# A ring of twelve half weight slots in place of six slots of pairs, in a two-layer hybrid decoder trunk

## The chip, the cores and the metric

The kernel runs on all 8 cores of one Trainium2 chip. Each core computes one of the 8 sequences of the batch; the cores don't speak to each other. The time is that of the slowest core, in device microseconds. Before the change the median of 3 runs is 1724.76 us (1724.57 to 1726.42).

## The reference, cut to what matters

Each of 2 layers does, on x of 2048 tokens by 1024 channels:

```
h = rmsnorm(x);  z = h @ w_in                     # 1024 -> 3072, 24 blocks of 128 columns
y = [ RG-LRU(z), HGRN2 in chunks of 64(z), gated short conv(z) ]   # each with a head norm
x = x + y @ w_out                                 # 1024 -> 1024
g, u = split(causal_conv3(rmsnorm(x) @ w_up))     # 1024 -> 2 x 2816
x = x + (silu(g) * u) @ w_down                    # 2816 -> 1024
x = x + sigmoid(x @ w_gate) * (p @ w_proj)        # 1024 -> 1024, 256 -> 1024
```

and a last rmsnorm follows. Weights and x are float32 in memory.

## The kernel before, in words

Channels lie on the partitions. A core works on tiles of 512 tokens, 4 tiles in each of 2 layers, 8 in all (t = 0 to 7). x stays in SBUF; the weights don't fit, so every tile loads all of its layer's weights again, through a ring of slots `wbf`. POOL issues these loads, and they turn float32 into bf16 on the way.

Five programs stand side by side, one for each of TensorE, ScalarE (ACT), VectorE (DVE), GpSimd (POOL) and SyncE (SP). What TensorE, ACT and DVE do, and in which order, is written out by hand in three strings (`PE_SEQ`, `ACT_SEQ`, `DVE_SEQ`, lines 62 to 96): each letter is one step of a kind, and the n-th letter of a kind is the n-th step of it. So the work of neighbouring tiles is mixed: while DVE and ACT do the mixer of tile t+1, TensorE does blocks of the feed-forward part of tile t. On TensorE the steps that read loaded weights are:

- I, 24 per tile: one block of 128 columns of the input projection, 8 matmuls of 512 columns (three blocks, with v, are 32 of 128). Bank accM.
- O, 8 per tile: one block of the output projection, 8 matmuls. Bank accM.
- U, 22 per tile: the up half and the gate half of one block, 8 + 8 matmuls. Banks accF and po.
- D, 16 per tile: half of the down projection's sum for one output block, 11 matmuls. Bank accF.
- g (PG), 8 per tile: one block of the PLE gate, 8 matmuls. Bank accF.

One load brings 2048 columns of bf16 for 128 partitions: two I blocks, two O blocks, the two halves of one U, or two PG blocks; a D half is 1408 columns and takes a slot of its own. `weights_of` (line 155) says which step waits for which load, and from it follows `STREAM`, the order of the loads, 464 in all. The second I, O or PG step of a pair finds its weights with `held` (line 376), without a wait. `w_read` (line 334) says which matmul group must be done before a slot is filled again: for I, O and PG it is the group of the second block.

`pool_program` (line 1061) goes through STREAM: for load qi it waits until load qi - 6 has been read, then issues. Two things stand between: the gate weights once in a layer, and, after PG block 0 or its pair, a wait until the tile's last down block is done, since p and the projection (w_pp) are laid into `a_buf`, which the down projection reads. SP loads x and stores the result.

Of the kernel before, what the change touches and what calls it, by code (L numbers as in the profile page):

```python
# [11 lines left out]
D = 1024  # L12
# [10 lines left out]
WSLOT = 2048  # L23
NTL = DEPTH * NT
NW = 6
# [16 lines left out]
G_PP = 58  # L42
GN = [2048] * 38 + [1408] * 16 + [2048] * 5
# [19 lines left out]
mIIIIIIIIIGIGGIIIIIIIIIIIIIImtttSqNSPINSXPhXNXhIhIIrIIIOOOOOOOOIIfGIGGIIIIUUUIIUIIUUUIUIUIUUIUIIUUUUUUUUUUDmDD  # L63
DDDtStNSDqtDDPDINSDPXXhNXhIhDDIIDrDDIOOIOOIOOOIgOgGIfgggGIgGgIIppIppgpIpIUUpUIpIIUUUUIUIIUUUIUUIIUUUUUUUUUDmDD
DDtSDDtNStDqNPDDXSDhPDXNDXhDIIhIDrDIOIIIOOOOOOIIgOgGfggIIGggGggpIpUpIppUIpppIUIUUIUIUUUIIIUIUUIIUUUUUUUUUUDmDD
DDtSDqtDNtSDPDNDXSDPXDIhIDNhDXIhDrDIOOOIOIOOOIIIgOgGIgfIgGggggpGppIIpppIIUUpUpIIUIUUUIIUUIUIIIUUUUUUUUUUUUDmDD
DDStDtDtqNSDPDNDXXSINDPDhDIXhDhDrDIIOIOIOIOOOOIOIggGgIfpgIGggggGIppIpppIIpIpUUUUIUUIUUUIUUIIUUIIIUUUUUUUUUDmDD
DDSDqtDStNDPNtDDSIXXIPDNDIhIhXDhDrDIOOODIOOIOOIOIggGIgggGfgpIggGIppIpppIIpIUpUUUUIUIUUUIIUUUIIIIUUUUUUUUUUDmDD
DDStDDqDtNtSDPIDNSXPDXDhIINhXIDhDrDDOOIIOOOOIOIOIggGpIggGgggGgIfppIIpppIIIpUUUpIUUIUUUUIUUUIUUIUIUUUUUIIUUDDDD
DtSDqDzSNDtDPNtDzSDDXDhNPXhXDhrDDOOOOOOOOggfggggppppggppppUUUUUUUUUUUUUUUUUUUUUUDDDDDDDDDzDDDDDDDggppppggggppp  # L70
# [3 lines left out]
mmmmmmmmnddIIIuIdduuaIIIgIggIqdIIldIIIlIIIeIIIlemmmImmmmmenqIkkkshxxxxxIxbbhjdhjjIIwIrrrrIuffffffuufIfIgIggiIU  # L74
UIIVIIUVUVIUVUIVUIVUVVUUVIIUVIUIVmmmVUImUVUVUmVqVUUVmmUVUVmUVlUaVVlenleeqIkkskxxxxxxbbIhhjhIjjwIIrrrrIHHHfuHHf
HHffuHffIffpgIuppipgIppgIpIpUUIIIIVUVUVUVIIUVVUUVVUIUVVIUUVIUqVVmImmmUmUVmUIVUVmUVUVImUVUVlUVVlaelnekekqksxxhx
xxxbbhjjhIIjwIrrrrIHHfHHIHHHuffffuffIHIfppigpIuIpgpppgpUUIIIVIUVUVIUVIVUUVIIUVIIUVVUUVIqVIamUmUVUVUVmmUVUVmUVm
mUVIUVUVUVmVllenleqekskkhxxxxxxbbhIjjIhwIjrrrrHHIHHffHfuHIHfuHIuIpgffpffIpiIpppgppgIUIUIIIVUVIUVUVUVUVUVIIVIUV
UIUVmUVmmVUUVUVmmImVUUVIUVmIUVmUVUVlUVVlaelenqekkqksxxxxxxbbhhIjjhwIjrrrrIIHHHIHffHufffHfHIfHIpgfppIiuIppupgpp
gIIUIUVUqIVVUIUVIUVVUIVUUVUVUVUIVIIUVIVmmUUVImmUVUmVqUVmmUVUVImUVlUVVleelneskkxakxxxxxbbhIhIIjjhwIjrrrrIffuHfH  # L80
fHHHfHIHfHIpfpfupIgpupiIpgppgIIUUVUIIVUVIUVVUIVUUVUVIqVIIUUVIVIUmVUmmUVImVmUUVUmVmUVUVmIUVUVlUVVlelenakeqskxxk
xxxxbbIhhjIhwjIjIrrrrHfHHHIfHHHuffufHffIIpIpgppfgppuppgiIIIUIUIVUVUVIVUVUUVUVqUVUIVUVIIUVUVUVUIVUqVIUIVVUVUUyI
VIVUUaVVlleleyyeykyysyyzyyxyyykxyxxkyxxbyzbhhjjhwjrrrrHfHffHHfHHHfHffpfpippppppUyUVUVUVUVUVVUUVUVUVUVUVUVUVUVU
VUVUVUVUVUVUVyyyyVyyyzHHHHHHHHppyyppyppyyyppyyz
"""
DVE_SEQ = """
dhhhhhhhhccddddcvvsdddgskigdkgkhhhphhphhhRyypRmnnnoaaavbvbbOcOOcOOOcOOffffffffUUVUVUVUVsUVUVUVVUUVUsVUiVVUUVUV
UVVUVUVUVUVUUVVgDgkgkDhhhpkhpDhhhyhyRDpRDmannnoaDaDbbbcOcvOODOvOOcOOsfffffPPPPfPPffUPsPUVVUiUVVUUVUVUVUVUVVUUV
UVVUVUVUVUVUVUVUVUUVVgDgkgkDpkDhphhhDhRyyphhhDRmnnanoDaabbbOcvvDcOOOOODOOscffffffffPPPPUPPPPUVsVUUViVUUVUVUVVU
VUUVVUVUVUVUVUVUVUVUVUUVUVVgDgkgkpDkDhhphhhRyDhhypRhDmnDnnoaDaabbbOcDOOcvOOOOvcOsffffffPPPfPfPPUPUPsVUVUVUVUVU  # L90
# [64 lines left out]
def weights_of(kind, s):  # L155

    if kind == "I" and s % 2 == 0:
        return [G_IN(s // 2)]
    if kind == "O" and s % 2 == 0:
        return [G_OUT(s // 2)]  # L160
    if kind == "U":
        return [G_UP(s)]
    if kind == "D":
        return [G_DN(s // 2, s % 2)]
    if kind == "PG" and s % 2 == 0:
        return [G_PG(s // 2)]
    return []
# [6 lines left out]
def _build():  # L174
# [159 lines left out]
    def w_read(qi):  # L334
        t, g = STREAM[qi]
        if g < 12:
            return s_mg, MGI[t, "I", 2 * g + 1]
        if g < 16:
            return s_mg, MGI[t, "O", 2 * (g - 12) + 1]
        if g < 38:  # L340
            return s_fg, FGI[t, "U", 2 * (g - 16) + 1]
        if g < 54:
            n, hf = (g - 38) // 2, (g - 38) % 2
            return (s_fg, FGI[t, "D", n]) if hf == 1 else (s_dnh, KC * t + n + 1)
        return s_fg, FGI[t, "PG", 2 * (g - 54) + 1]
# [11 lines left out]
    def pe_program():  # L357
# [18 lines left out]
        def held(t, g):  # L376
            return wbf[QI[t, g] % NW]

# [108 lines left out]
        def O(t, n):  # L487
            w = weights(t, G_OUT(n // 2)) if n % 2 == 0 else held(t, G_OUT(n // 2))
            wv = w[:, 0:2048].rearrange("p (k n) -> p k n", k=8)
            pst = take(MBANK[t, "O", n], s_xw, 8 * t + n + 1)  # L490
            for a, k in enumerate((6, 7, 3, 4, 5, 0, 1, 2)):
                if n == 0:
                    if a < 2:
                        e.wait_ge(s_ysc, 2 * t + a + 1)
                    elif a < 5:
                        e.wait_ge(s_yhg, 3 * t + a - 1)
                    else:
                        e.wait_ge(s_yrg, 3 * t + a - 4)
                y = cb[:, k - 6, :] if k >= 6 else y6[:, k, :]
                i_ = mm(pst[:], wv[:, k, 128 * (n % 2):128 * (n % 2) + 128], y, a == 0, a == KC - 1)  # L500
# [21 lines left out]
        def Dn(t, s):  # L522
            n, hf = s // 2, s % 2
            wv = weights(t, G_DN(n, hf))[:, 0:1408].rearrange("p (k n) -> p k n", k=11)
# [3 lines left out]
            for k in range(11):  # L528
                j = 11 * hf + k
                if n == 0:  # L530
                    e.wait_ge(s_a, FC * t + j + 1)
                i_ = mm(bank[b][:], wv[:, k, :], a_buf[:, j, :], j == 0, j == FC - 1)
            i_.then_inc(s_fg if hf == 1 else s_dnh, 1)

        def PG(t, n):
            w = weights(t, G_PG(n // 2)) if n % 2 == 0 else held(t, G_PG(n // 2))
            wv = w[:, 0:2048].rearrange("p (k n) -> p k n", k=8)
            pst = take(FBANK[t, "PG", n], s_pgt, 8 * t + n + 1)
            for k in range(KC):
                if n == 0:  # L540
                    e.wait_ge(s_hyP, 8 * t + k + 1)
                i_ = mm(pst[:], wv[:, k, 128 * (n % 2):128 * (n % 2) + 128], a_buf[:, 8 + k, :], k == 0, k == KC - 1)
# [518 lines left out]
    def pool_program():  # L1061
# [9 lines left out]
        for qi, (t, g) in enumerate(STREAM):  # L1071
# [5 lines left out]
            if t % NT == 0 and g == G_IN(2):  # L1077
# [88 lines left out]
def _pack_weights(inp, l):  # L1166
# [8 lines left out]
    out = [rows(np.concatenate([w_in[:, 128 * n:128 * n + 128] for n in IO[2 * g:2 * g + 2]], axis=1)) for g in range(12)]
    out += [rows(w_out[:, 256 * g:256 * g + 256]) for g in range(4)]
    out += [np.concatenate([rows(w_up[:, h * DFF + 128 * j:h * DFF + 128 * j + 128]) for h in range(2)], axis=1)
            for j in range(FC)]
    out += [rows(w_dn[1408 * hf:1408 * hf + 1408, 128 * n:128 * n + 128]) for n in range(KC) for hf in range(2)]
    out += [rows(w_pg[:, 256 * g:256 * g + 256]) for g in range(4)]  # L1180
# [27 lines left out]
```

## Time and profile before

| what | value |
|---|---|
| median of the runs | 1724.76 us |
| the profiled execution | 1723.56 us |
| its span on the slowest core (core 2) | 1722.2 us |
| spans of the 8 cores | 1699.6 to 1722.2 us |
| TensorE busy on core 2 | 1621.7 us, 8840 matmuls recorded |
| DVE, ACT, POOL busy | 1275.1, 1083.9, 258.4 us |
| moved by DMA on core 2 | 247.96 MB in 79881 packets |
| weight load of 512 KB (as bf16), issue to landing | median 10.2 us, 336 of them |
| weight load of 352 KB, issue to landing | median 5.9 us, 128 of them |

The span goes from the first to the last instruction of a core, and the execution's own time is 1.4 us more. All views below are of core 2 unless a group says otherwise. Bytes are those written in SBUF; a weight load reads twice as many. The line of DMA in tenths gives the mean busy share of 16 DMA engines in 40 equal slices of the window.

### The profile page before, as it was taken

The page shows a single profiled execution, that of the slowest core. Times are in us where ns is not written, and L with a number is a line of the kernel's source. Part 1 is how long each engine was busy: PE and PEld are TensorE (multiplying, and loading weights), DVE is VectorE, ACT ScalarE, POOL GpSimd, SP SyncE. Part 2 cuts the span into 40 slices and gives each one's busy share as a digit, 9 for nine tenths or more (in the row PEclk, how much of TensorE's full clock was granted, in tenths as well). Part 3 has the DMA queues.
Part 4 walks back from the last instruction along what each step waited for, and adds up shares of the span by engine and source line. Part 5 has one row for each costly group of instructions (what it writes and reads, how often), then busy time and mean ns, then how long its engine had stood idle before and what let it go on. Part 6 is the DMA issues. An engine that isn't in the chain of part 4 may idle for free.

```text
span 1722.2 us, 27493 instructions; the slowest of 8 cores (1699.6 to 1722.2 us)
## 1 busy us (share of the span) xinstructions
PE 1621.7 (94%) x8840; PEld 759.6 (44%) x9008; DVE 1275.1 (74%) x2231; ACT 1083.9 (63%) x2051; POOL 258.4 (15%) x486
## 2 busy tenths in 40 slices
PE   5879999999999999999998999999999999999996
PEld 2434444444444444444444444444444444444442
DVE  4475897577985879758895688948798388878944
ACT  3857685555765675655765578656676566855724
POOL 1001111111111111111111111111111111111110
PEclk9879999999999999999999999999999999999998
DMA  9938999978979997988969888888987978999985
GB/s 175 157 86 134 149 148 161 161 121 134 154 119 155 155 160 122 137 148 141 159 97 159 149 134 146 134 142 150 160 126 116 172 133 150 147 182 165 146 134 141
DMA packets 79881, 247.96 MB, mean 144 GB/s; under 512 B 8448, under 2 KB 11136, under 8 KB 79744
## 3 DMA queue, kind: packets, MB, share of 16 engines
q0 software_dynamic: 70432, 229.01, 82.8%
q1 hardware_dynamic: 9312, 17.18, 3.3%
q8 instruction: 79, 1.29, 0.3%
q14 instruction: 58, 0.48, 0.1%
HBM read 466.76 MB, written 8.39 MB: 276 GB/s over the span
## 4 chain that ended last, share of the span: by engine, by line
PE 70%; DMA 11%; DVE 9%; ACT 5%; issue 4%; POOL 0%; SPq 0%; DVEq 0%; ACTq 0%; POOLq 0%
PE ps_accF L362 33%; PE ps_accM L362 21%; PE ps_po L362 16%; DMA sb_wbf<-w 11%; DVE sb_fbuf L815 5%; ACT sb_fbuf L569 2%; ACT L569 1%; DVE sb_x_res L815 1%; DMA sb_x_res<-x 0%; DVE sb_a_buf L812 0%; ACT sb_hyM L569 0%; DVE sb_rI L812 0%; ACT sb_rA L569 0%; DVE sb_rU L982 0%; DVE sb_fbuf L819 0%
## 5 line engine op out<-in xcount | busy, mean ns | idle before, releaser
L815 DVE SCALAR_TENSOR_TENSOR sb_fbuf<-sb_fbuf,sb_par 128x512 bf16<-128x512 bf16 x704 | 481.7, 747 | 64.5 <-ACT sb_fbuf L569 64.1
L1076 POOL DMA_DIRECT2D sb_wbf<-w x464 | 247.2, 535 | 1417.6 <-PE ps_accM L362 601.3
L362 PE MATMUL ps_accF<-sb_a_buf,sb_wbf 128*128 128x512 bf16 x1864 | 435.8, 382 | 23.5 <-DMA sb_wbf<-w 9.1
L362 PE MATMUL ps_accM<-sb_hyM,sb_wbf 128*128 128x512 bf16 x1314 | 313.3, 385 | 15.1 <-DMA sb_wbf<-w 11.6
L362 PE MATMUL ps_po<-sb_hyF,sb_wbf 128*128 128x512 bf16 x1381 | 317.6, 380 | 6.0 <-DMA sb_wbf<-w 4.6
L362 PE MATMUL ps_accF<-sb_hyF,sb_wbf 128*128 128x512 bf16 x1378 | 315.7, 379 | 3.3 <-DMA sb_wbf<-w 1.8
L362 PEld LDWEIGHTS ps_accF<-sb_a_buf,sb_wbf 128*128 128x128 bf16 x1920 | 184.2, 98 | 247.2 <-issue 38.4
L362 PEld LDWEIGHTS ps_po<-sb_hyF,sb_wbf 128*128 128x128 bf16 x1408 | 137.8, 98 | 172.1 <-issue 8.5
L362 PEld LDWEIGHTS ps_accF<-sb_hyF,sb_wbf 128*128 128x128 bf16 x1408 | 137.0, 98 | 168.1 <-issue 6.1
L362 PEld LDWEIGHTS ps_accM<-sb_hyM,sb_wbf 128*128 128x128 bf16 x1344 | 131.9, 99 | 176.2 <-issue 27.7
L569 ACT ACTIVATE sb_fbuf<-ps_accF 128x512 bf16<-128x512 f32 x176 | 98.9, 592 | 84.2 <-PE ps_accF L362 83.8
L569 ACT ACTIVATE sb_fbuf<-sb_fbuf 128x512 bf16<-128x512 bf16 x176 | 110.3, 627 | 65.0 <-DVE sb_fbuf L815 63.5
L569 ACT ACTIVATE sb_fbuf<-ps_po 128x512 bf16<-128x512 f32 x176 | 99.0, 591 | 42.0 <-PE ps_po L362 41.4
L569 ACT ACT_TABLE_LOAD x84 | 107.8, 1283 | 8.4 <-PE ps_po L362 5.9
L362 PE MATMUL ps_accM<-sb_kk,sb_wbf 128*128 128x512 bf16 x376 | 92.6, 379 | 1.4 <-DVE sb_kk L815 0.9
L819 DVE TENSOR_SCALAR sb_fbuf<-sb_fbuf,sb_par 128x512 bf16<-128x512 bf16 x176 | 61.8, 351 | 37.7 <-ACT sb_fbuf L569 33.6
L812 DVE TENSOR_TENSOR sb_a_buf<-sb_fbuf 128x512 bf16<-128x512 bf16 x176 | 72.3, 421 | 23.5 <-ACT sb_fbuf L569 17.7
L812 DVE TENSOR_TENSOR sb_x_res<-sb_x_res,ps_accF 128x512 f32<-128x512 f32 x96 | 65.3, 681 | 28.7 <-PE ps_accF L362 27.6
L569 ACT ACTIVATE sb_fbuf<-ps_accF,sb_par 128x512 bf16<-128x512 f32 x88 | 60.5, 687 | 24.4 <-DVE sb_a_buf L812 23.9
L815 DVE SCALAR_TENSOR_TENSOR sb_hyF<-sb_x_res,sb_par,sb_kdT 128x512 bf16<-128x512 f32 x64 | 44.2, 746 | 42.1 <-ACT sb_kdT L569 42.1
L812 DVE TENSOR_TENSOR ps_accF<-sb_a_buf,ps_accF 128x512 f32<-128x512 bf16 x32 | 22.2, 692 | 71.7 <-PE ps_accF L362 71.7
L812 DVE TENSOR_TENSOR sb_x_res<-sb_x_res,ps_accM 128x512 f32<-128x512 f32 x64 | 43.1, 684 | 42.6 <-PE ps_accM L362 42.6
(126 smaller groups left out, 1694.1 us busy)
## 6 DMA issues: line engine op xcount, KB each, us to landing
sb_wbf<-w POOLq DMA_DIRECT2D x336, 512.0 KB, 10.2
sb_wbf<-w POOLq DMA_DIRECT2D x128, 352.0 KB, 5.9
out<-sb_x_res SPq DMA_DIRECT2D x32, 256.0 KB, 7.8
sb_x_res<-x SPq DMA_DIRECT2D x3, 2048.0 KB, 18.5
sb_a_buf<-w POOLq DMA_DIRECT2D x8, 512.0 KB, 15.4
sb_x_res<-x SPq DMA_DIRECT2D x8, 256.0 KB, 7.6
sb_a_buf<-p POOLq DMA_DIRECT2D x8, 256.0 KB, 12.8
sb_wgt<-w_gates POOLq DMA_DIRECT2D x2, 192.0 KB, 12.3
```

The costliest lines, as they stand in the source:

```text
L362: return e.matmul(out, lhsT, rhs, start=start, stop=stop, skip_group_check=skip)
L569: return e.activation(out=out, in_=in_, func=func, **kw)
L812: return e.tensor_tensor(out=out, in0=in0, in1=in1, op=op)
L815: return e.scalar_tensor_tensor(out=out, in0=in0, scalar=scalar, in1=in1, op0=op0, op1=op1)
L819: return e.tensor_scalar(out=out, in0=in0, scalar1=s1, scalar2=None, op0=op0)
L1076: e.dma_start(out=wbf[sl][:, 0:n], in_=src).then_inc(s_wld[sl], 16)
```

## The change

- WSLOT is 1024 and NW is 12: twelve slots of half the width, the same bytes.
- I, O and PG load one block each, U two loads of one block (the up block first), and each D half two loads, of 6 and 5 blocks of 128 rows (768 and 640 columns). There are 928 loads.
- Each step waits for each of its loads; `held` is gone. `w_read` names each block's own group. The down steps raise s_dnh after each quarter but the last.
- The packing of the weights in memory follows; the gate weights are loaded after I block 5.
- The three strings are made anew. They hold the same letters as often.

```
-WSLOT = 2048
+WSLOT = 1024
-NW = 6
+NW = 12
-def G_IN(g): return g
-def G_OUT(g): return 12 + g
-def G_UP(j): return 16 + j
-def G_DN(n, hf): return 38 + 2 * n + hf
-def G_PG(g): return 54 + g
+def G_IN(p): return p
+def G_OUT(n): return 24 + n
+def G_UP(j, a): return 32 + 2 * j + a
+def G_DN(n, q): return 76 + 4 * n + q
+def G_PG(n): return 108 + n
+DN_AT = [0, 6, 11, 17, 22]
+GN = [1024] * 76 + [768, 640, 768, 640] * 8 + [1024] * 8 + [2048]
...
 PE_SEQ = """
...
-DtSDqDzSNDtDPNtDzSDDXDhNPXhXDhrDDOOOOOOOOggfggggppppggppppUUUUUUUUUUUUUUUUUUUUUUDDDDDDDDDzDDDDDDDggppppggggppp
-ggpz
+DtSDqDzSNDtDPDtNzSDXDXhPDhNXDhrDDOOOOOOOgOgfggggppppggppppUUUUUUUUUUUUUUUUUUUUUUDDDDDDDzDDDDDDDDDgpggpppgggppp
+ggpz
...
 def weights_of(kind, s):
-    if kind == "I" and s % 2 == 0:
-        return [G_IN(s // 2)]
+    if kind == "I":
+        return [G_IN(s)]
...
     if kind == "U":
-        return [G_UP(s)]
+        return [G_UP(s, 0), G_UP(s, 1)]
     if kind == "D":
-        return [G_DN(s // 2, s % 2)]
+        return [G_DN(s // 2, 2 * (s % 2)), G_DN(s // 2, 2 * (s % 2) + 1)]
...
     def w_read(qi):
         t, g = STREAM[qi]
-        if g < 12:
-            return s_mg, MGI[t, "I", 2 * g + 1]
+        if g < 24:
+            return s_mg, MGI[t, "I", g]
...
-            n, hf = (g - 38) // 2, (g - 38) % 2
-            return (s_fg, FGI[t, "D", n]) if hf == 1 else (s_dnh, KC * t + n + 1)
+            n, q = (g - 76) // 4, (g - 76) % 4
+            return (s_fg, FGI[t, "D", n]) if q == 3 else (s_dnh, 3 * (KC * t + n) + q + 1)
...
         def U(t, j):
-            w = weights(t, G_UP(j))
             for a, half in enumerate((1, 0)):
-                wv = w[:, 1024 * half:1024 * half + 1024].rearrange("p (k n) -> p k n", k=8)
+                wv = weights(t, G_UP(j, a))[:, 0:1024].rearrange("p (k n) -> p k n", k=8)
...
-            for k in range(11):
-                j = 11 * hf + k
-                if n == 0:
-                    e.wait_ge(s_a, FC * t + j + 1)
-                i_ = mm(bank[b][:], wv[:, k, :], a_buf[:, j, :], j == 0, j == FC - 1)
-            i_.then_inc(s_fg if hf == 1 else s_dnh, 1)
+            for q in (2 * hf, 2 * hf + 1):
+                lo, hi = DN_AT[q], DN_AT[q + 1]
+                wv = weights(t, G_DN(n, q))[:, 0:128 * (hi - lo)].rearrange("p (k n) -> p k n", k=hi - lo)
+                for j in range(lo, hi):
+                    if n == 0:
+                        e.wait_ge(s_a, FC * t + j + 1)
+                    i_ = mm(bank[b][:], wv[:, j - lo, :], a_buf[:, j, :], j == 0, j == FC - 1)
+                i_.then_inc(s_fg if q == 3 else s_dnh, 1)
...
-            if t % NT == 0 and g == G_IN(2):
+            if t % NT == 0 and g == G_IN(5):
                 gate_weights(l)
```

## Rows read from the trace of the kernel before

**Rows 1.** The page: busy time, share of the span, instructions; and the chain by engine.
```profile
PE 1621.7 (94%) x8840; PEld 759.6 (44%) x9008; DVE 1275.1 (74%) x2231; ACT 1083.9 (63%) x2051; POOL 258.4 (15%) x486
...
PE 70%; DMA 11%; DVE 9%; ACT 5%; issue 4%; POOL 0%; SPq 0%; DVEq 0%; ACTq 0%; POOLq 0%
```

**Rows 2.** All cores: span and mean granted TensorE clock.
```profile
core 0: 1700.7 us, clock 0.984
...
core 2: 1722.2 us, clock 0.982
```

**Rows 3.** Waits of TensorE, 45 to 1640 us: total us, times, longest us.
```profile
PE ps_accF L362 <- DMA sb_wbf<-w: 10.3, 9, 2.5
PE ps_po L362 <- DMA sb_wbf<-w: 4.6, 3, 2.9
PE ps_accM L362 <- DMA sb_wbf<-w: 3.9, 5, 0.9
```

**Rows 4.** Waits of TensorE, 0 to 45 us.
```profile
PE ps_accM L362 <- DMA sb_wbf<-w: 8.6, 3, 5.3
```

**Rows 5.** Waits of TensorE on core 0, the whole run.
```profile
PE ps_accM L362 <- DMA sb_wbf<-w: 4.8, 3, 3.5
...
PE ps_accF L362 <- DMA sb_wbf<-w: 3.1, 4, 1.2
```

**Rows 6.** Waits of POOL, the whole run.
```profile
POOL sb_wbf L1076 <- PE ps_accM L362: 601.3, 108, 34.3
POOL sb_wbf L1076 <- PE ps_accF L362: 554.4, 191, 10.7
```

**Rows 7.** Timeline, 355 to 400 us: start, us, what, [idle before, releaser].
```profile
368.26 1.59 POOL L1076 DMA_DIRECT2D sb_wbf<-w  x3 [14.15 <-PE ps_po L362]
...
391.00 5.30 PE L362 MATMUL ps_po<-sb_hyF,sb_wbf 128*128 128x512 bf16 x16 [2.91 <-DMA sb_wbf<-w]
```

**Rows 8.** DMA engines in tenths, 355 to 400 us.
```profile
DMA  9999995100000659999999999989999999999999
```

**Rows 9.** Chain of waits: start, us, what (an up step; two down halves).
```profile
355.20 3.45 PE ps_accF L362 x16
...
266.13 4.75 PE ps_accF L362 x22
```

**Rows 10.** The page, DMA queues: packets, MB, share of 16 engines.
```profile
q0 software_dynamic: 70432, 229.01, 82.8%
q1 hardware_dynamic: 9312, 17.18, 3.3%
```

**Rows 11.** The page, costliest groups: POOL's weight loads.
```profile
L1076 POOL DMA_DIRECT2D sb_wbf<-w x464 | 247.2, 535 | 1417.6 <-PE ps_accM L362 601.3
```

**Rows 12.** DMA, 1690 to 1722 us: 40 slices; weights.
```profile
GB/s 215 210 205 225 200 230 210 200 225 200 220 118 0 0 0 0 0 0 0 0 0 0 0 0 0 0 0 233 95 0 0 49 374 318 338 364 389 397 369 36
...
q0 software_dynamic: 540, 1.95, 30.5%
```

**Rows 13.** DMA, 89 to 96 us: x alone.
```profile
q1 hardware_dynamic: 1040, 2.10, 87.1%
```

**Rows 14.** DMA, 20 to 45 us: weights (q0) and x (q1).
```profile
q0 software_dynamic: 968, 3.20, 78.5%
q1 hardware_dynamic: 688, 1.41, 22.9%
```

**Rows 15.** DMA, 1576 to 1620 us: up loads, each alone.
```profile
q0 software_dynamic: 1839, 6.69, 94.2%
```

**Rows 16.** DMA, 1642 to 1682 us: down loads.
```profile
q0 software_dynamic: 1736, 4.50, 77.4%
```

**Rows 17.** DMA, 372 to 397 us: loads behind each other.
```profile
DMA packets 1075, 3.96 MB, mean 158 GB/s; under 512 B 112, under 2 KB 112, under 8 KB 1073
```

**Rows 18.** Timeline of the end.
```profile
1686.63 1.61 POOL L1076 DMA_DIRECT2D sb_wbf<-w  x3
...
1695.47 7.07 PE L362 MATMUL ps_accF<-sb_a_buf,sb_wbf 128*128 128x512 bf16 x32 [0.53 <-DMA sb_wbf<-w]
```

More of the change, by code:

```diff
@@ L73 @@
 ACT_SEQ = """
[L74 to L83, printed above, removed]
@@ L85 @@
+VUVUVUVUVUVUVyyyyVyyyzHHHHHHHHpypppyyppyyppyyyz
 """
 DVE_SEQ = """
[L87 to L90, printed above, removed]
@@ L96 @@
+UUVUVUVUVUVUVUVUsVUVUVUVUVUVVUVUVUVUVUVUVUUVVgDgkkgpDkhDhhhhyyphhhRDpmRnnnDoaDaabbbcOOcOvODODOvOOPcPfPffPPPfff
+ffPUUPVUVUVUsVUVUVVUVUVUVUVUVUUVUVUVUVUsiVVUUVVUUVVDggkkgDpkDyypzzDzzzzzRzpDzzzmnnzRnoDaaazzbbDbOOODOzzOOOOfff
+fffffPPPPPPPPUUVUVUVUVUVVUVUVUVUVUVUVUVUVUVUVUVUVUVUVUUVVDDDDzDzzzzzDzDDPPPPPPzPPzzzzzzzz
 """
@@ L155, in weights_of @@
 def weights_of(kind, s):
-    if kind == "I" and s % 2 == 0:
-        return [G_IN(s // 2)]
-    if kind == "O" and s % 2 == 0:
-        return [G_OUT(s // 2)]
+    if kind == "I":
+        return [G_IN(s)]
+    if kind == "O":
+        return [G_OUT(s)]
     if kind == "U":
-        return [G_UP(s)]
+        return [G_UP(s, 0), G_UP(s, 1)]
     if kind == "D":
-        return [G_DN(s // 2, s % 2)]
-    if kind == "PG" and s % 2 == 0:
-        return [G_PG(s // 2)]
+        return [G_DN(s // 2, 2 * (s % 2)), G_DN(s // 2, 2 * (s % 2) + 1)]
+    if kind == "PG":
+        return [G_PG(s)]
     return []
@@ L335, in w_read @@
         t, g = STREAM[qi]
-        if g < 12:
-            return s_mg, MGI[t, "I", 2 * g + 1]
[L338 to L342, printed above, removed]
-            n, hf = (g - 38) // 2, (g - 38) % 2
-            return (s_fg, FGI[t, "D", n]) if hf == 1 else (s_dnh, KC * t + n + 1)
-        return s_fg, FGI[t, "PG", 2 * (g - 54) + 1]
+        if g < 24:
+            return s_mg, MGI[t, "I", g]
+        if g < 32:
+            return s_mg, MGI[t, "O", g - 24]
+        if g < 76:
+            return s_fg, FGI[t, "U", g - 32]
+        if g < 108:
+            n, q = (g - 76) // 4, (g - 76) % 4
+            return (s_fg, FGI[t, "D", n]) if q == 3 else (s_dnh, 3 * (KC * t + n) + q + 1)
+        return s_fg, FGI[t, "PG", g - 108]
     def ev(t, n):
@@ L374, in weights @@
             return wbf[qi % NW]
-        def held(t, g):
-            return wbf[QI[t, g] % NW]
         def MN(t, s):
@@ L1173, in rows @@
         return w.reshape(-1, 128, w.shape[1]).transpose(1, 0, 2).reshape(128, -1)
[L1175 to L1180, printed above, removed]
+    out = [rows(w_in[:, 128 * n:128 * n + 128]) for n in IO]
+    out += [rows(w_out[:, 128 * n:128 * n + 128]) for n in range(KC)]
+    out += [rows(w_up[:, h * DFF + 128 * j:h * DFF + 128 * j + 128]) for j in range(FC) for h in (1, 0)]
+    out += [rows(w_dn[128 * DN_AT[q]:128 * DN_AT[q + 1], 128 * n:128 * n + 128]) for n in range(KC) for q in range(4)]
+    out += [rows(w_pg[:, 128 * n:128 * n + 128]) for n in range(KC)]
     out += [rows(w_pp)]
```

59 lines of the change are left out of this document (32 added, 27 removed).

## The prediction

> **What bounds the kernel now.** I read the page first: TensorE is busy 94% of the span, and the chain that ended last is 70% TensorE and 11% weight loads [rows 1]. So the kernel is a stream of matmuls, and a gain must come out of TensorE's idle time. The view of all cores came next. The cores fall into two groups: four end near 1700 us and four near 1720 us, here core 0 and core 2 [rows 2]. The same program with the same data sizes runs on both, so I compared their waits. In the body of core 2, from 45 to 1640 us, TensorE waits for weight loads 10.3 + 4.6 + 3.9 = 18.8 us, in 17 places [rows 3]; core 0 waits 4.8 + 3.1 = 7.9 us in its whole run [rows 5], core 2 with its start [rows 4] 27 us and more. The difference of some 20 us is nearly that of the spans, 21.5 us. The slowest core is what is timed, so weight loads that are late on the slow cores are what can be won.
>
> **Why the loads are late.** Every load is issued by POOL in ring order, and POOL waits until TensorE has left the slot six loads back. The wait on an accF group (the up and down projections, one step per slot) averages 554.4/191 = 2.9 us; on an accM group (input and output projections, two steps per slot) 601.3/108 = 5.6 us [rows 6]. One place shows the difference. Before its load at 368.3 POOL had waited 14.15 us for one slot [rows 7]: the slot's first block was used, its second only several steps later, up and other steps lying between. The DMA engines ran dry meanwhile: five slices of 0, in a window where each slice is 1.1 us [rows 8]. Then three loads leave at once, the queue is behind, and TensorE stands 2.91 us at 391.0 with smaller waits ahead of it [rows 7]. The other waits of the body mostly follow such a hold of an I, O or PG pair. It isn't a lack of slots on average: an up step takes 3.45 us for 16 matmuls and two down halves 4.75 us for 22 [rows 9], so a slot of 1 MB in memory (0.52 MB as bf16) is needed every 3.45 us, 152 GB/s of bf16 written.
>
> **The change, part by part.**
>
> *Slots of one block.* The ring holds the same bytes (12 x 1024 against 6 x 2048 columns), but no slot waits for a second step. A load can leave as soon as one block of 8 matmuls (1.73 us) is done. Where POOL now waits 14 us in rows 7, it would wait about one block at a time, and the engines stay fed. I take the 18.8 us of the body as gone but for 2 us, which I leave for the places where p and the PLE projection are loaded in between: -16.8 us. Bounds: 0 (the late loads are only late elsewhere) and -18.8.
>
> *Start.* TensorE waits 8.6 us for its first loads [rows 4], while x is still loading beside them. Half a load can be used half a load earlier, which is at most 1.7 us for one that arrives in 3.45; the six or so loads of this stretch cost more as twelve (below, 0.3 us each). I take 0, between -1.7 and +1.8.
>
> *Twice as many loads.* Issue: 464 more at 535 ns [rows 11] are 248 us of POOL, which waits 1.4 ms anyway; 1.07 us for two halves is within both 3.45 and 2.37 us. Engines: packets grow by 464 x 144 = 66,816 of half the bytes (128 rows and 16 semaphore writes per load). What an added packet costs isn't in the trace, so I bound it from packet times, share x 16 engines x window / packets. (a) Loads with the pair's other core done: .305 x 512/540 = 289 ns at 3.6 KB written, 7.2 KB read [rows 12]; x alone: .871 x 112/1040 = 94 ns at 2.0 KB read [rows 13]. A line through both has 18 ns at zero bytes. (b) Both kinds in one crowded stretch: 324 ns at 6.6 KB read and 133 at 2.0 KB [rows 14]: 47 ns. (c) Up loads one at a time 361 ns at 7.3 KB [rows 15], down loads 285 at 5.2 KB [rows 16]: 98 ns, but here each load finds an idle engine and pays a start that a queued one hides. Nine packets per engine: 0.16, 0.43 or 0.89 us for each added load. I take 0.3, between (a) and (b), since loads queued behind each other are the case that matters. The engines are busy 82.8 + 3.3 = 86.1% of 1722 us, 1483 us [rows 10]; 464 x 0.3 adds 139, giving 1622 of about 1705. That is near full, but under it. The point from which this decides is (1722 - 1483)/464 = 0.52 us. In a crowded backlog 1 MB takes 0.524 MB/158 GB/s = 3.32 us [rows 17], with 0.3 it is 3.6 us against 3.45 used; over 22 up steps the ring loses 22 x 0.17 = 4 us of its lead, and a full ring holds eleven halves ahead, 19 us, less the median of 10.2 us to landing (the table of the page above): 9. So no wait in the sum: 0.
>
> The Trainium skill (DMA: Bandwidth & Descriptors, section Bandwidth) says to batch loads to 1 MiB and more, and its fit gives each a fixed 2 us: laid end to end, 464 x 2 = 928 us more, an estimate by that page. The trace disagrees with laying them end to end: loads overlap, as the packet times here show. Its figure of about 358 GB/s of HBM for each of two busy cores fits: 158 GB/s written is 316 read here [rows 17], against 200 to 230 written once the neighbour is done [rows 12]. If that limit makes the backlog, part of the packets' own cost is hidden under it.
>
> *Three added waits of TensorE per pair of halves* (a second one in each up step, one more in each down half) and a third semaphore step per down block: the second half was issued right behind the first. What is queued behind such a wait is the next matmul group, then ACT and DVE, which read its bank. 0 while the loads lead; if they don't, that is the second rival.
>
> *End.* In tile 7 POOL waits for the last down block before it loads p, the projection and PG. Now PG blocks 0 and 1 are there already, the next three loads go at 1686.6 and hold PE until 1695.5 [rows 18]. Afterwards only block 0 is there, but block 1 is half as large and first behind the projection. One block, 1.7 us, moves behind the wait, and most of it fills the gap that is there: +1.0, between 0 and +1.7.
>
> *The three orders.* The same steps, 884 on TensorE, and the same matmuls; only neighbours change places. I take 0 and keep ±5 us for other waits: TensorE's idle time is 1722.2 - 1621.7 = 100 us on core 2 [rows 1], over 70 of it not loads, and an order can shift a few us of it.
>
> Sum on core 2: 1722.2 - 16.8 + 0 + 1.0 + 0 = 1706.4. The cores near 1700 lose their few us too and don't become the bound. The profiled execution took 1723.6, 1.4 over its span, and the median of the runs is 1.2 above that: 1706.4 + 2.6 = 1709. Twelve small slots should also take off some small waits of the fast cores' kind, and the slow cores may end up with less than they have in common now; I don't count it but lean to the lower side: **1707 us**, with its own range 1696 to 1718.
>
> **Rivals.**
>
> 1. *The loads bound the kernel (slower).* Place: up stretches and the last tile. Price: over 0.52 us for each added load. For it speaks (c), and (b) is close with 0.43; against it, that (c) has start costs, and that the neighbour's traffic in part sets the crowded price. At 0.6 us: 1483 + 278 = 1761 us of engine time, 1762 us. At 0.89 it would be 1483 + 413 = 1896. The page's rule on small loads points this way. Chance 0.17.
>
> 2. *What is won is given back.* Loads cost 0.45 us each, so the lead is gone in half of the up stretches and about 17 us of waits return at new places. 1724 us. It would show as many waits under 1 us in up steps. Chance 0.08.
>
> 3. *The new orders bring waits of their own* of 10 to 20 us behind ACT and DVE, while the load waits go. For it: TensorE already waits for ACT at the square sums and DVE at the chunk states. Against: the same steps in nearly the same places. 1722 to 1735, say 1730. Chance 0.06.
>
> Forecast 0.69.
>
> **How the numbers follow.** About 0.2%, 3.5 us, is what a measurement of this kernel can tell from no change. Faster: the forecast, 0.69, and 0.02 of the rivals 2 and 3. Same: 0.07, from rival 2 and the edge of 3. Slower: 0.22. The range reaches from 1694 to 1750: below lies a case in which the start and small waits gain too (0.07), above it most of the first rival (0.13).
>
> **What would show it.** POOL's mean wait on accM groups about that of accF; no dry slices of several us outside the chunk stages; TensorE's waits for loads on the slow cores under 12 us; the two groups of cores within 10 us of each other; packets about 137,000, and q0 plus q1 at 92 to 96%. Wrong: q0 at 100% with many short load waits (rival 1 or 2), or load waits gone and the span unchanged (rival 3).

## The result and the profile after

The changed kernel takes **1705.97 us** (1705.82 to 1707.77, 4 runs); the kernel before, run beside it on the same chip, 1724.76 us. The ratio is 0.9892, interval 0.9875 to 0.9909: some 18 us less. The forecast was 1707 us with a range of 1694 to 1750. The profiled execution took 1707.8 us, 1.1 more than its span. All times and ratios leave out executions in which one die (cores 0 to 3, or 4 to 7) ran far below the other's clock and some per cent longer.

The page of the kernel after: busy time, the queues, the chain by engine, the costliest group of POOL, and the loads (count, KB each, us to landing). It answers to [rows 1, 10, 11].

```profile
PE 1631.8 (96%) x9008; PEld 757.1 (44%) x9008; DVE 1278.8 (75%) x2231; ACT 1086.9 (64%) x2054; POOL 505.7 (30%) x950
...
q0 software_dynamic: 137248, 229.04, 94.9%
q1 hardware_dynamic: 9312, 17.18, 3.6%
...
PE 71%; DVE 13%; ACT 7%; issue 4%; DMA 4%; POOL 0%; SPq 0%; ACTq 0%; DVEq 0%; POOLq 0%
...
L1070 POOL DMA_DIRECT2D sb_wbf<-w x928 | 494.6, 535 | 1130.6 <-PE ps_accF L363 524.5
...
sb_wbf<-w POOLq DMA_DIRECT2D x672, 256.0 KB, 6.9
sb_wbf<-w POOLq DMA_DIRECT2D x128, 192.0 KB, 5.0
sb_wbf<-w POOLq DMA_DIRECT2D x128, 160.0 KB, 4.8
```

To be seen: the chain holds 4% DMA where it held 11%; the loads are 928 at an unchanged 535 ns each; the same 229 MB take 94.9% of the engines where they took 82.8%. (Part of the difference in TensorE's busy time and count is records that the trace of before lacks, 8840 of 9008 matmuls. TensorE has the same work.)

All cores after, to be read against [rows 2]:

```profile
core 0: 1706.7 us, clock 0.986
core 1: 1698.7 us, clock 0.987
core 2: 1705.1 us, clock 0.986
core 3: 1696.9 us, clock 0.988
core 4: 1697.9 us, clock 0.989
core 5: 1702.8 us, clock 0.988
core 6: 1695.4 us, clock 0.988
core 7: 1703.8 us, clock 0.986
```

The slow core of each pair of neighbours has come down by 15.5 us in the mean (cores 1, 2, 5, 7 before, 0, 2, 5, 7 after), the other by 4 us, and the pairs are now 4.9 to 8.4 us apart. The slowest core of the profiled execution is now core 0, so the page is read on core 0, and where stages are subtracted, core 2 is set against core 2.

TensorE's waits for weight loads on core 2 after (total us, times, longest us), first in the body from 45 to 1640 us, then in the start; they answer to [rows 3, 4]:

```profile
PE ps_accM L363 <- DMA sb_wbf<-w: 3.9, 2, 2.4
```

```profile
PE ps_accM L363 <- DMA sb_wbf<-w: 5.3, 3, 4.0
```

With 1.6 us for one other, the body has 5.5 us in 3 places where it had 18.8 in 17. POOL's waits on core 0, whole run [rows 6], and the DMA engines in tenths, 355 to 400 us [rows 8]:

```profile
POOL sb_wbf L1070 <- PE ps_accF L363: 524.5, 451, 5.8
POOL sb_wbf L1070 <- PE ps_accM L363: 357.5, 231, 25.2
POOL sb_wbf L1070 <- PE ps_po L363: 217.4, 179, 2.1
```

```profile
DMA  9999999999999998889999999999999999999979
```

The mean wait on an accM group is now 357.5/231 = 1.55 us against 524.5/451 = 1.16 on an accF group; it was 5.6 against 2.9. The five dry slices of this stretch are gone.

**One place got worse, the end.** The timeline of tile 7's end on core 2 after (start, us, what, idle before and releaser), POOL and then TensorE:

```profile
1661.13 0.70 POOL L1075 DMA_DIRECT2D sb_a_buf<-p  x1 [12.44 <-PE ps_accF L363]
1661.82 0.56 POOL L1077 DMA_DIRECT2D sb_a_buf<-w  x1
1662.37 3.72 POOL L1070 DMA_DIRECT2D sb_wbf<-w  x7
```

```profile
1661.44 4.01 PE L363 MATMUL ps_accF<-sb_a_buf,sb_wbf 128*128 128x512 bf16 x8 [0.87 <-ACT sb_a_buf L563]
1672.08 1.01 PE L363 MATMUL ps_accF<-sb_a_buf 128*128 128x512 bf16 x2 [6.63 <-DMA sb_a_buf<-w]
1673.38 4.76 PE L363 MATMUL ps_accF<-sb_a_buf,sb_wbf 128*128 128x512 bf16 x16 [0.29 <-DMA sb_wbf<-w]
```

And the same place before, on core 2, of which [rows 18] hold the neighbouring rows:

```profile
1685.38 0.70 POOL L1081 DMA_DIRECT2D sb_a_buf<-p  x1 [11.36 <-PE ps_accF L362]
...
1685.70 4.22 PE L362 MATMUL ps_accF<-sb_a_buf,sb_wbf 128*128 128x512 bf16 x8 [0.87 <-ACT sb_a_buf L569]
1690.14 2.57 PE L362 MATMUL ps_accF<-sb_a_buf,sb_wbf 128*128 128x512 bf16 x7 [0.22 <-issue]
1693.03 1.05 PE L362 MATMUL ps_accF<-sb_a_buf 128*128 128x512 bf16 x4 [0.32 <-DMA sb_a_buf<-w]
```

Before, TensorE had two PG blocks to work on while p and the projection were loading, and waited 0.32 us for the projection. After, the order has one block ahead of it, and TensorE waits 6.63 us. From the issue of p to the end of the span it is 1705.1 - 1661.1 = 44.0 us, against 1722.2 - 1685.4 = 36.8: 7.2 us worse. Up to that issue the core is 24.3 us ahead. The two make the 17.1 us between the spans. Core 2 shows the largest difference: on the four slower cores this wait was 0.3 to 2.0 us before and is 6.6 to 7.5 after, on the other four 1.4 to 3.8 before and 3.4 to 5.8 after.

How long the loads of this place took, before (core 2, 1684 to 1698 us) and after (core 2, 1661 to 1674 us): count, KB each, median us from issue to landing.

```profile
sb_wbf<-w POOLq DMA_DIRECT2D x3, 512.0 KB, 10.6
sb_a_buf<-w POOLq DMA_DIRECT2D x1, 512.0 KB, 6.7
```

```profile
sb_wbf<-w POOLq DMA_DIRECT2D x7, 256.0 KB, 13.6
sb_a_buf<-w POOLq DMA_DIRECT2D x1, 512.0 KB, 10.0
```

So the added 6.3 us of waiting have two parts: the projection lands 3.3 us later after its issue, and the rest is the PG block that no longer covers it.

### The profile page after: what moved, and what is told of

Its sections match the earlier page's. It is cut to its first block, busy times and chain, and to the rows that moved or that the text cites. A ratio compares the mean times of both kernels' runs of the same rounds, so it can differ in the third digit from the quotient of the medians.

```text
span 1706.7 us, 29050 instructions; the slowest of 8 cores (1695.4 to 1706.7 us)
## 1 busy us (share of the span) xinstructions
PE 1631.8 (96%) x9008; PEld 757.1 (44%) x9008; DVE 1278.8 (75%) x2231; ACT 1086.9 (64%) x2054; POOL 505.7 (30%) x950
## 3 DMA queue, kind: packets, MB, share of 16 engines
q0 software_dynamic: 137248, 229.04, 94.9%
## 4 chain that ended last, share of the span: by engine, by line
PE 71%; DVE 13%; ACT 7%; issue 4%; DMA 4%; POOL 0%; SPq 0%; ACTq 0%; DVEq 0%; POOLq 0%
PE ps_accF L363 34%; PE ps_accM L363 23%; PE ps_po L363 15%; DVE sb_fbuf L809 8%; DMA sb_wbf<-w 3%; ACT sb_fbuf L563 3%; ACT L563 1%; DVE sb_a_buf L806 1%; DVE sb_hyM L809 1%; DMA sb_x_res<-x 1%; DVE sb_fbuf L813 0%; DVE sb_x_res L809 0%; ACT sb_hyM L563 0%; ACT sb_rA L563 0%; DVE sb_rU L976 0%
## 5 line engine op out<-in xcount | busy, mean ns | idle before, releaser
L1070 POOL DMA_DIRECT2D sb_wbf<-w x928 | 494.6, 535 | 1130.6 <-PE ps_accF L363 524.5
L363 PE MATMUL ps_accF<-sb_a_buf,sb_wbf 128*128 128x512 bf16 x1920 | 442.6, 382 | 13.7 <-DVE sb_a_buf L806 7.9
L363 PEld LDWEIGHTS ps_accM<-sb_hyM,sb_wbf 128*128 128x128 bf16 x1344 | 130.2, 98 | 169.1 <-issue 20.7
L563 ACT ACTIVATE sb_hyF<-sb_x_res 128x512 bf16<-128x512 f32 x64 | 39.6, 627 | 69.2 <-DVE sb_x_res L806 69.1
L563 ACT ACTIVATE sb_fbuf<-ps_po,sb_par 128x512 bf16<-128x512 f32 x88 | 60.5, 687 | 33.8 <-DVE sb_a_buf L806 33.8
```

Source lines behind the costliest of these rows:

```text
L363: return e.matmul(out, lhsT, rhs, start=start, stop=stop, skip_group_check=skip)
L563: return e.activation(out=out, in_=in_, func=func, **kw)
L1070: e.dma_start(out=wbf[sl][:, 0:n], in_=src).then_inc(s_wld[sl], 16)
```

## The experiments

Theory **H** in what follows: the gain comes from slots that aren't held for a second step. The orders matter little. Each kernel was timed beside the kernel before, on three other chips: experiments 1, 2, 3 and 7 on one, 4, 5 and 6 on a second, 8 and 9 on a third. So kernels are compared by their ratios.

**1. The new ring with the old orders.** ring_old_orders is the changed kernel with the three order strings of the kernel before:

```
 PE_SEQ, ACT_SEQ, DVE_SEQ: those of the kernel before
 NW = 12, WSLOT = 1024 and one block per load stay
```

> The ring of twelve half slots with the three order strings of the kernel before. Theory H (holds): the gain comes from slots that no longer wait for the second block of a pair, so the body's load waits fall from 18.8 us on core 2 to under 7 and POOL's mean wait on accM groups from 5.6 to under 2 us; time 1706 to 1710, ratio to before 0.988 to 0.992. Theory O (orders): the gain comes from the new order of steps, the ring alone gives little: 1718 to 1725. The end keeps its old order (two PG blocks first), of which one now stands behind the projection's load: under either theory PE waits 2 to 5 us there.

Measured: 1708.4 us, ratio 0.9907 (0.9892 to 0.9922). TensorE's waits for loads on its slowest core, core 2, whole run:

```profile
PE ps_accF L363 <- DMA sb_wbf<-w: 8.3, 1, 8.3
PE ps_accM L363 <- DMA sb_wbf<-w: 2.8, 3, 1.9
```

The 2.8 us lie in the first 45 us; the body has none. Without one edit to the order, all 18.8 us of [rows 3] are gone and 5.8 of the 8.6 of [rows 4]. What this gives is given back in part at the end: 8.3 us in one wait, that of PG block 1, whose load now stands behind p and the projection. So the end waits with the old order too: it is the ring of one block per load that leaves only PG block 0 in place ahead of them. POOL's mean wait on accM is 364.7/236 = 1.55 us, as in the changed kernel. The ring is the gain, and the orders are worth some 0.0015 of the ratio, 2.5 us, which the intervals don't tell from none (the granted clock was also lower here, 0.982 to 0.985 over the cores against 0.986 to 0.989 in the changed kernel).

**2. The old ring with the new orders.**

```
 WSLOT = 2048, NW = 6, two blocks per load: as before
 PE_SEQ, ACT_SEQ, DVE_SEQ: those of the changed kernel
```

> The ring of six pair slots with the three new order strings. Theory H: the holds are still there, load waits of the slow cores stay at 20 us or more, and the new end (one PG block, then the first projection block) waits some 6 us for the projection's load: 1725 to 1735. Theory O: 1706 to 1712.

Measured: 1741.9 us, ratio 1.0109 (1.0093 to 1.0126), slower by more than either theory said. POOL's longest class of waits and TensorE's longest, on its slowest core:

```profile
POOL sb_wbf L1076 <- PE ps_accM L362: 641.4, 109, 28.9
...
PE ps_accM L362 <- DMA sb_wbf<-w: 29.0, 10, 6.4
```

An order made for slots that come free one block at a time opens some gaps between the two steps of a pair, and the old ring pays for each: 641.4/109 = 5.9 us of hold, and 29 us of waits in 10 places. At its end TensorE waits 3.5 us for the projection, less than the 6 expected. So the new orders are no improvement by themselves; they need the new ring.

**3. The old ring, each load issued as two.** This adds 464 loads as the change does, while the slots are still held for both steps. Two things differ from the loads of the change: a half is 4 KB out of each row of 8 KB in memory, where the change packs each block by itself, and a step waits for both halves before its first matmul.

```
-            e.dma_start(out=wbf[sl][:, 0:n], in_=src).then_inc(s_wld[sl], 16)
+            for lo, hi in ((0, n // 2), (n // 2, n)):
+                e.dma_start(out=wbf[sl][:, lo:hi], in_=src[:, lo:hi]).then_inc(s_wld[sl], 16)
```

> The kernel before, each of its 464 weight loads issued as two loads of half the columns into the same slot; slots, holds and orders are as before. It prices 464 more loads by themselves. Theory P (the share is the price): q0 rises from 82.8% to about 94%, each added load costs the engines 0.43 us as the kernel after shows, and since every backlog behind a hold is worked off more slowly the load waits of the slow cores grow from 28 to 40 us or more: 1733 to 1745. Rival (overlapping packets count twice in the share, the real price is near 0.16 us): 1724 to 1729.

Measured: ratio 1.0167 (1.0149 to 1.0184), some 29 us slower, above both expectations. On its slowest core TensorE waits for loads in 38 places:

```profile
PE ps_accM L362 <- DMA sb_wbf<-w: 26.0, 15, 6.9
PE ps_accF L362 <- DMA sb_wbf<-w: 18.3, 14, 3.1
PE ps_po L362 <- DMA sb_wbf<-w: 4.8, 7, 1.5
PE ps_accF L362 <- DMA sb_a_buf<-w: 2.3, 2, 2.0
```

464 added loads, which the new ring carries with hardly a wait, cost 29 us here. By the page the engines are less busy than in the changed kernel: q0 87.9% and q1 3.2% of a span of 1754.1 us. After a hold the queue has to catch up, and with small loads that seems to go more slowly; with no holds there is little to catch up. That is argued: the two rings show that added loads are dear where slots are held, not in what way, and no run separates the holds from the two differences named above.

**4. The changed kernel with loads of a quarter.** The edit of experiment 3, made in the changed kernel: 1856 loads of 512 columns and less.

> The new kernel with each of its 928 loads issued as two into the same half slot: 1856 loads. It asks where the number of loads begins to bound the kernel. By the share the new kernel pays 0.42 us of engine time for each added load; 928 more with half the rows' length would ask for 1681 + 0.42 x 928 = 2070 us of engine time, so theory P says the loads bound the kernel: 1850 to 2070, TensorE waiting for loads everywhere. If overlap hides most of it (0.16 us each, 1483 + 0.16 x 1392 = 1706), 1710 to 1760.

Measured: 1718.6 us, ratio 0.9983 (0.9969 to 0.9997). Its queues and its loads:

```profile
q0 software_dynamic: 270880, 229.10, 102.9%
...
sb_wbf<-w POOLq DMA_DIRECT2D x1344, 128.0 KB, 7.5
```

By the ratios another 928 loads cost some 16 us, 0.017 us each, where the 464 of experiment 3 cost 29 us, 0.062 each. Part of the 16 us is clock: cores 0 to 3 of this chip show a granted clock of 0.982 in the mean with this kernel, cores 4 to 7 0.986, and the slowest of cores 4 to 7 has a median of 1712.6 us against 1704.0 in the changed kernel, 8.6 us or 0.009 for each load. The bound by engine time, 1850 to 2070 us, is out. And the share of the engines is over 100%: the times of packets on an engine must overlap, so their sum isn't a load that has to fit into the span. A rival built on that sum, such as my first one, has no such point of decision at 100%. The price isn't nothing either: beyond the change, smaller loads lose 9 to 16 us. (They too are pieces of longer rows in memory.)

**5. Larger loads on the free ring.** whole_up makes the ring one piece of memory and loads the two halves of an up pair together into two neighbouring half slots, which are released as one; 758 loads. whole_up_dn does the same for the down halves; 630 loads.

```
-    wbf = [sb(f"wbf{i}", [128, WSLOT], BF16) for i in range(NW)]
+    wall = sb("wbf", [128, NW * WSLOT], BF16)
...
-        return [G_UP(s, 0), G_UP(s, 1)]
+        return [G_UP(s)]
```

> The new kernel, its ring in one piece, with each up step's two halves brought by one load of 2048 columns into two neighbouring half slots: 758 loads in place of 928, no holds, new orders. Theory P (464 added loads cost 28 us by themselves, seen when they were split on the old ring): 170 of them taken back give up to 10 us on the slow cores, body load waits of core 2 from 5.5 to about 2: 1700 to 1704 against 1706. Theory N (once no slot is held the added loads cost nothing, as the lead covers them): 1705 to 1707. The other way (a pair waits for two half slots, so the lead is half a slot less): 1708.

> As the last, and each down half in one load of 1408 columns again, over two half slots: 630 loads. A down half now fills 1408 of 2048 columns as in the old ring. q0 falls from 94.9% to about 87%. Theory P: 1698 to 1703. Theory N: 1705 to 1707, as the new kernel.

Measured: 1711.9 us, ratio 0.9941 (0.9926 to 0.9957), and 1711.8 us, ratio 0.9932 (0.9918 to 0.9947), against the changed kernel's 0.9892. But the difference lies on one half of the chip. The medians of the cores of whole_up, 0 to 3 and then 4 to 7:

```profile
die 0 (median of its cores): 1704.0 us, clock 0.985
die 1 (median of its cores): 1698.8 us, clock 0.987
```

The profiled execution of the changed kernel has 1701.9 and 1700.3 us there, at 0.986 and 0.988. Over all executions the granted clock is 0.983 in the mean on cores 0 to 3, with either kernel, and 0.988 and 0.987 on cores 4 to 7. The slowest of cores 4 to 7 has a median of 1703.6 us in whole_up and 1705.0 in whole_up_dn; in the changed kernel it is 1704.0, at a clock of 0.988. So on the cores that ran at the same clock as the changed kernel's, larger loads are neither faster nor clearly slower, and theory P, that 170 loads taken back are worth up to 10 us, is out. The engines' share falls (q0 90.6 and 86.6%), and nothing is won by it. The loads of whole_up:

```profile
sb_wbf<-w POOLq DMA_DIRECT2D x170, 512.0 KB, 7.7
sb_wbf<-w POOLq DMA_DIRECT2D x332, 256.0 KB, 9.0
```

The 9.0 us are not to be set against the 6.9 of the changed kernel's page, which has its quick up loads among them (a median of 6.4 us on core 0): counted by step, the loads of I, O and PG land after 9.5 us on core 0 of the changed kernel and 9.2 on core 0 of whole_up. Nor do TensorE's waits for weight loads say that larger loads hurt: they are 8.1 + 4.3 us on the slowest core of whole_up and 4.4 on that of whole_up_dn, against 6.8 to 11.1 on the four slower cores of the changed kernel. Within these sizes the loads' number isn't what costs.

The second kernel also says which of the finer slots matter. It loads up pairs and down halves whole, as the kernel before does; of the ring's change it keeps that the blocks of an I, O or PG pair come free one by one. With the same new orders the ratio goes from 1.0109 (experiment 2) to 0.9932 by that, and to 0.9892 by the rest: most of the gain comes from the pairs that two steps had held (the runs are from different chips).

**6. A ring of ten half slots.**

```
-NW = 12
+NW = 10
```

> The new kernel with ten half slots in place of twelve. Theory L (what was gained is lead, a held pair costs half a slot each time): two halves fewer bring back much of the load waits, 1714 to 1725. Theory H (the gain is that no slot waits for a second step; ten free slots are still ahead of a load's 7 us): 1706 to 1711.

Measured: 1709.0 us, ratio 0.9931 (0.9912 to 0.9950). Two slots fewer, a sixth of the lead, cost some 0.004; the slowest of cores 4 to 7 has a median of 1707.5 us against 1704.0, so here it isn't the clock of cores 0 to 3 alone. TensorE waits 9.7 + 3.1 us for weight loads on the slowest core, in a profiled execution that took 1716.4 us. The bytes are a sixth fewer than in the old ring, and the kernel is still faster than it: the number of slots isn't what was short there; that they were held was.

**7. The end, loaded elsewhere.** In tile 7 p and the projection go into hyF, which nobody reads after the last up step. POOL then needn't wait for the last down block.

```
+    wpp_z = hyF[:, 0:4, :].rearrange("p j t -> p (j t)")
+    pT_z = hyF[:, 4:6, :]
...
-                e.wait_ge(s_fg, FGI[t, "D", KC - 1])
+                e.wait_ge(s_fg, FGI[t, "U", 43] if z else FGI[t, "D", KC - 1])
```

> The new kernel, but in tile 7 alone p and the PLE projection are loaded into hyF, free there once the up steps are done, so POOL doesn't wait for the last down block before them. Theory: the 6.8 us that TensorE waits for the projection behind PG block 0, and what its clock loses by it, go: 1697 to 1701 against 1706 of the new kernel, ratio to before 0.984 to 0.986. Rival (the loads only move in among the down loads, which then are late): 1704 to 1707.

Measured: 1701.7 us, ratio 0.9870 (0.9856 to 0.9883), some 4 us under the changed kernel by the ratios, between the two expectations; the two intervals overlap by a little (0.9875 to 0.9883). The row that had the 6.8 us on core 0, on this kernel's slowest core:

```profile
1666.80 0.59 PE L365 MATMUL ps_accF<-sb_hyF 128*128 128x512 bf16 x2 [1.53 <-ACT sb_a_buf L566]
```

TensorE now waits 1.5 us there, for ScalarE. The wait shrank by 5.3 us and the time by about 4, so it most likely was on the path that sets the end; part of it is taken back, as PG block 1 now waits for its load:

```profile
1667.71 5.30 PE L365 MATMUL ps_accF<-sb_a_buf,sb_wbf 128*128 128x512 bf16 x16 [0.32 <-DMA sb_wbf<-w]
```

**8. The same edit in the kernel before.** If the late end is a thing of the change, the edit brings next to nothing there.

> The kernel before with one edit, the same as in tail_hyf: in tile 7 p and the PLE projection are loaded into hyF and no longer wait for the last down block. E (the long end wait comes from the change, since there only one PG block stands ahead of the projection): before, TensorE had two PG blocks for this stretch and waited 0.5 us, so the edit brings little here: 1720 to 1725 us, ratio 0.998 to 1.001, against 4 us in the changed kernel. A (the end was as late before, and the edit is worth as much in either kernel): 1720 to 1722 less, that is 1718 to 1721, ratio 0.996 to 0.997. If the slow cores are ended by something else than their tail, no difference at all.

Measured: 1721.8 us beside 1723.4, ratio 0.9989 (0.9980 to 0.9999). That is 1.9 us by the ratio, with 0.2 and 3.4 as ends, and the expectation had 0.998 to 1.001. The rival had 0.996 to 0.997, outside the interval. On core 2 the end had 0.5 + 0.3 us of waits for loads to win; they are gone, and its span is 1722.4 where it was 1722.2. So on the slower cores, which set the time, the long end wait is new; the other cores had 1.4 to 3.8 us of it before.

**9. Two PG blocks ahead of the projection.** The edit of experiment 7 and, at the end of tile 7, the old succession:

```
-...DDDDDDDDDgpggpppgggppp        (TensorE)
+...DDDDDDDDDggppppggggppp
-...HHHHHHHHpypppyyppyyppyyyz     (ScalarE)
+...HHHHHHHHppyyppyyppyppyyyz
```

> The changed kernel with the edit of tail_hyf, and at the end of tile 7 TensorE takes two PG blocks and then four projection blocks (as in the kernel before) in place of one, one, two, three; ScalarE follows. tail_hyf left a wait of 1.5 us of the first projection block for ScalarE, with a table load of 1.3 us in it. If PG block 1 is there by then (it was issued as early as the ring allows, 15 us ahead): that wait is filled, 1699 to 1702 us against 1701.9. If it isn't there (the rival, as in ring_old_orders, where block 1 came 8.3 us late behind the projection): 1703 to 1707.

Measured: 1702.6 us, ratio 0.9875 (0.9860 to 0.9890), no difference from experiment 7. On its slowest core:

```profile
1659.01 4.01 PE L365 MATMUL ps_accF<-sb_a_buf,sb_wbf 128*128 128x512 bf16 x8 [0.87 <-ACT sb_a_buf L566]
1668.82 3.57 PE L365 MATMUL ps_accF<-sb_a_buf,sb_wbf 128*128 128x512 bf16 x8 [5.80 <-DMA sb_wbf<-w]
```

PG block 1 isn't there: 5.80 us. So the rival's wait came, while the time lies between the two expectations. POOL issued that load at 1647.5 us, right behind the projection, 21.3 us ahead of its use. The loads issued from 1650 to 1670 us take a median of 23.6 us to land on this core:

```profile
sb_wbf<-w POOLq DMA_DIRECT2D x4, 256.0 KB, 23.6
out<-sb_x_res SPq DMA_DIRECT2D x1, 256.0 KB, 19.4
```

Output of an earlier tile leaves beside them (q1 24.5% in this stretch). Experiment 7's trace has the same: from 1649 to 1672 us its loads of one block take a median of 20.7 us, and PG block 1 starts at 1667.7, where here it starts at 1668.8. So with either order it is the arrival of that load that sets this stretch. The lowest ratio of all runs is that of experiment 7, with 9 and the edge of the changed kernel within its interval.

Behind the wait the granted clock is 0.50 from 1668.9 to 1672.1 us: these 8 matmuls take 3.57 us, where a block takes 1.73 at the full clock.

## Why the prediction was right, and where it was not

**Held slots: right, and shown.** I had -16.8 us for the body's load waits; on core 2 they fell from 18.8 to 5.5, -13.3. With the orders left alone they fell to none (experiment 1). The 3.5 us missing are waits that the old orders on the new ring don't show. POOL's mean waits, the dry slices, the packets (137,248) and the distance of the two groups of cores (7.4 us between their means) came as listed. The load waits of the slow cores did not: under 12 us holds for the body alone (2.7 to 6.3), while over the whole run they are 13.6 to 17.7, most of it the start and the end.

**Start: half missed, to the good side.** I took 0 between -1.7 and +1.8. The load waits of the start fell by 3.3 us on core 2, and with the old orders by 5.8. In the mean of the four slower cores they fell by some 1.8 us (8.6, 8.6, 6.9 and 1.6 before, 0.2, 5.3, 6.6 and 6.6 after), so part of core 2's gain is that core's own. The bound came from how much earlier the first half load is there, once, and left out that each of the three waits of that stretch can gain. With the old orders a wait of 3.7 us for VectorE appears in the same stretch, so it is worth less than it looks.

**Price of the added loads: the step that was sized wrongly, without an effect on the sum.** I took 0.3 us of engine time each, between (a) 0.16 and (b) 0.43, and forecast 92 to 96%. It is 98.5% on core 0: (94.9 + 3.6)% of 1706.7 is 1681 us, 198 more than the 1483 of before, 0.43 us for each of 464, which is (b). On core 7 the same packets take less, 95.8% with q1, which is inside the forecast:

```profile
q0 software_dynamic: 137248, 229.04, 92.4%
```

In the same way, with the old orders (experiment 1), q0 and q1 take 91.5 + 3.4% of 1707.8 on core 2, 1621 us, or 0.30 for each load. So the same packets have no fixed time. Experiment 4 then shows that the kernel runs with more than 100%. The step that failed is the reasoning, not only the number: 0.52 us as "the point from which this decides" took the sum of packet times for a load that the engines have to get through one after the other. The first rival (1762 us) falls.

The Trainium skill (DMA: Bandwidth & Descriptors, section Bandwidth) has loads batched to 1 MiB and more; the fixed 2 us per load that the prediction takes from it stand in that page's section Anatomy of one DMA. On this ring up loads of 1 MB in memory were no faster than those of half that size (experiment 5), and quarter loads were slower (0.9983 against 0.9892). So its direction holds in experiment 4, and in experiment 3, where the small loads stand behind holds, and no further than one block (512 KB in memory, 256 KB as bf16).

**The end: the step that failed.** I had +1.0 us, between 0 and +1.7. It was +7.2 from the issue of p to the end of the span, 6.3 of them in one wait (6.63 against 0.32). I wrote "one block, 1.7 us, moves behind the wait, and most of it fills the gap that is there", and so looked at whether PG block 1's load would be there. Two things were overlooked. First, the cover: with one block per load only PG block 0 is in place, whatever the order. The new order puts the first projection block next and waits for the projection; the old order puts PG block 1 next and waits 8.3 us for its load, which stands behind p and the projection (experiment 1). Nothing was left that could fill the gap. Second, the projection lands 3.3 us later after its issue than before, 10.0 us against 6.7.

The seven small loads issued behind it within 3.7 us, in place of three large ones within 1.6, don't explain that. In experiment 3 six small loads follow it, and it lands 6.7, 6.9, 7.0 and 7.9 us after its issue on the four slower cores; on the slowest, core 4, from 1717 to 1730 us:

```profile
sb_wbf<-w POOLq DMA_DIRECT2D x6, 256.0 KB, 9.9
sb_a_buf<-w POOLq DMA_DIRECT2D x1, 512.0 KB, 6.7
```

What fits these numbers better is the neighbour of the pair, taking both cores of a pair to start together. Before, the slower core issues the projection at 1682.0 to 1686.1 us, when the last weight load of its neighbour has landed (1677.0 to 1681.6). After, the two cores of a pair are only 5 to 8 us apart, so the slower one issues it at 1657.7 to 1662.2 while the neighbour's last loads are still on their way (they land at 1670.7 to 1676.6), and it takes 10.0 to 10.8 us on all four. By this account the loss at the end is in part the price of the gain ahead of it. No run isolates it.

Experiment 7 takes this term back by about 4 us and experiment 8 shows that on the slower cores it wasn't there before.

**Orders 0 ±5.** About -2.5 us in the sum (0.9892 against 0.9907), by the result and experiment 1, of a size that can't be told from nothing. Apart they aren't neutral: on the old ring the new ones cost some 19 us. The third rival (1730 us) falls for the pair of ring and orders, and for the orders alone 1742 us were measured, above its 1722 to 1735. The second rival (1724) falls as well: waits under 1 us in up steps don't show.

**The sum.** On core 2: load waits of the body -13.3, of the start -3.3, the end +7.2; that is -9.4 of -17.1. The other -7.7 lie ahead of the end. TensorE's waits for ScalarE in the body of core 2 fell from 16.0 to 11.5 us, 4.5 of them, those for VectorE rose by 1.5. The remaining 5 us have a candidate that the sum left out: the clock behind the waits. Core 2's mean granted clock is 0.982 before and 0.986 after, and from 45 to 245 and 245 to 445 us it is 0.92 and 0.98 before, 0.95 and 1.00 after. At the lower of the two levels (1.2 and 2.4 GHz) a matmul takes twice as long, as behind the wait of experiment 9; so (1 - 0.982) x 1722.2 = 31.0 us of matmul time were lost before at the most and (1 - 0.986) x 1705.1 = 23.9 after, 7 us less. That is an estimate and an upper bound, since TensorE is idle in part of that time. So the forecast, 1.0 us from the time, was close in part by luck: a missed loss at the end met gains in the start, in small waits and in the clock that the sum had at 0, besides the 2 us that I leant to.

**Which core is slow.** I had two groups of cores, one of each pair of neighbours (0 and 1, 2 and 3, and so on) in each. The spans of further executions say more. In 35 executions of the kernel before, beside the experiments, each of the 140 pairs has its two cores 11.4 to 24.4 us apart, and which of the two is the slower one changes from one execution to the next of the same kernel. In the four executions of the changed kernel the pairs are 4.9 to 10.3 us apart. So being slow belongs to neither a core nor a kernel: one of each pair falls behind, and the change makes the gap smaller. What decides which one wasn't tested. The body's load waits of the four slow cores, those for the projection included, were 16.8 to 19.6 us before and of the others 3.2 to 5.3; after, all eight lie between 1.4 and 6.3.

## What to carry to other kernels

Make a ring's slot the piece that one step consumes: a slot held for a second, later step drains the queue, and that costs more than the loads that are saved (0.9907 with the ring alone), while doubling the loads without freeing the slots makes it worse (1.0167). When the cover of a load that waits for a buffer's last reader is an order of small steps, count which steps ahead of it have their weights in place, again for each new order and each new size of load, and look for another buffer that is free earlier. Don't take a sum of packet times for a bound: compare loads by the waits that they leave on the engine that matters.

## What the runs showed of the hardware

- The share of the DMA engines adds up packet times that overlap: 102.9% + 3.8% of the span in an execution that still took 1722.8 us. The same 137,248 packets took 92.4% of the span on one core of the changed kernel and 94.9% on another.
- Of two neighbouring cores with the same work one falls behind in every execution, by 11.4 to 24.4 us of 1720 in the kernel before and 4.9 to 10.3 in the changed one, and not always the same one.
- The projection's 512 KB landed 6.7 us after its issue with three large loads behind it, 6.7 with six small ones (experiment 3), and 10.0 with seven small ones while the neighbour was loading too.
- With the chip's cores 0 to 3 at a granted clock of 0.983 and cores 4 to 7 at 0.988 (whole_up), the slowest core of the first took 1710.8 us and of the second 1703.6, medians of six executions.
- In experiment 9, loads of one block late in the last tile, with output leaving beside them, took 23.6 us to land; at the same place of the changed kernel, issued 11 to 15 us later, they took 13.6.
